# Two attention pieces held between the norm's roots and the up-projection

**Profile.** How to read it: one execution, slowest core, us unless ns; L and a number is a source line. 1 busy time by engine, 2 the same in 40 slices (tenths; PEclk the granted TensorE clock), 3 DMA queues, 4 the chain that set the end, 5 groups by cost and what they waited for, 6 DMA issues and landing times.

```text
span 3356.1 us, 54535 instructions
## 1 busy us (share of the span) xinstructions
PE 3216.6 (96%) x18534; PEld 2424.9 (72%) x18535; DVE 1703.6 (51%) x2588; ACT 1137.6 (34%) x2457; POOL 1579.3 (47%) x1265
## 2 busy tenths in 40 slices
PE   7999999899899899999999999999999999899999
PEld 5777786566566677777777777777777778787777
DVE  4222222488788545535445544444553444666565
ACT  3333333489789433212103312210331220232220
POOL 2322222266566555544445544543654454565553
PEclk9999999899899899999999999999999999999999
DMA  7223211301100457777796767688666765222222
GB/s 273 94 100 117 98 44 37 109 2 52 52 2 14 162 197 253 256 245 260 264 309 214 236 229 245 224 274 293 202 231 228 254 208 159 73 78 76 76 76 82
DMA packets 235494, 536.91 MB, mean 160 GB/s; under 512 B 27600, under 2 KB 57536, under 8 KB 214218
## 3 DMA queue, kind: packets, MB, share of 16 engines
q1 hardware_dynamic: 200072, 354.12, 32.2%
q10 hardware_dynamic: 35137, 179.22, 14.9%
HBM read 498.70 MB, written 34.55 MB: 159 GB/s over the span
## 4 chain that ended last, share of the span: by engine, by line
PE 56%; DVE 6%; issue 2%; DMA 1%; ACT 1%; DVEq 0%; ACTq 0%
PE ff_pB L1689 49%; PE s_pZ L1285 4%; PE s_pO L1299 3%; DVE ff_conv L1981 1%; DVE s_left L1363 1%; DMA ff_w<-in_w_units 1%; PE s_pZ L1291 0%; DVE ff_x L1908 0%; ACT ff_conv L1773 0%; DVE ff_conv L1983 0%; DVE ff_act_in L1997 0%; DVE s_kpage L1974 0%; DVE s_stop L1367 0%; DVE s_kpage L1971 0%; DVE ff_rs L1990 0%
## 5 line engine op out<-in xcount | busy, mean ns | idle before, releaser
L1689 PE MATMUL ff_pB<-ff_act_in,ff_w 128*128 128x256 f32 (+1 forms) x2496 | 617.0, 392 | 22.8 <-ACT ff_act_in L1768 14.6
L1689 PEld LDWEIGHTS ff_pB<-ff_act_in,ff_w 128*128 128x128 f32 x2496 | 475.6, 194 | 134.0 <-issue 45.7
L2037 POOL TENSOR_TENSOR ff_sums<-ff_w 128x512 f32<-128x512 f32 (+1 forms) x152 | 191.4, 1259 | 696.5 <-PE ff_pB L1689 565.8
L1981 DVE SCALAR_TENSOR_TENSOR ff_conv<-ff_raw,k_vecT,ff_conv 128x512 f32<-128x512 f32 x352 | 377.6, 1073 | 91.9 <-ACT ff_raw L1780 85.7
L1908 DVE SCALAR_TENSOR_TENSOR ff_x<-ff_pB,k_mod,ff_x 128x256 f32<-128x256 f32 (+2 forms) x448 | 214.2, 480 | 387.1 <-PE ff_pB L1689 383.7
L1179 POOL TENSOR_TENSOR at_stop<-at_stop,at_left 128x512 f32<-128x512 f32 (+3 forms) x320 | 311.6, 999 | 186.3 <-ACT at_stop L1118 180.3
L1803 ACT ACTIVATE ff_raw<-ff_pB 128x256 f32<-128x256 f32 (+1 forms) x352 | 136.0, 388 | 762.1 <-PE ff_pB L1689 756.8
L1689 PE MATMUL ff_pB<-ff_diff_up,ff_sums 128*128 128x256 f32 (+1 forms) x1600 | 388.0, 384 | 4.2 <-DVE ff_diff_up L1884 4.1
L1957 DVE TENSOR_TENSOR ff_raw<-ff_raw,ff_pB 128x256 f32<-128x256 f32 (+1 forms) x264 | 111.3, 424 | 475.6 <-PE ff_pB L1689 475.6
L1689 PEld LDWEIGHTS ff_pB<-ff_diff_up,ff_sums 128*128 128x128 f32 x1600 | 300.7, 190 | 68.5 <-issue 16.2
L2049 POOL TENSOR_TENSOR ff_raw<-ff_raw,ff_conv 128x512 f32<-128x512 f32 (+1 forms) x88 | 119.3, 1356 | 298.0 <-ACT ff_raw L1786 123.4
(11 more groups left out here) (248 smaller groups left out, 5039.7 us busy)
## 6 DMA issues: line engine op xcount, KB each, us to landing
ff_w<-in_w_units ACTq DMA_DIRECT2D x136, 1024.0 KB, 5.9
s_kpage<-in_cache_k SPq DMA_DIRECT2D x512, 256.0 KB, 4.0
s_vpage<-in_cache_v SPq DMA_DIRECT2D x512, 256.0 KB, 3.1
in_ada<-in_w_ada SPq DMA_DIRECT2D x16, 1024.0 KB, 4.9
ff_w<-in_w_units ACTq DMA_DIRECT2D x16, 768.0 KB, 4.6
in_w<-in_w_in SPq DMA_DIRECT2D x5, 2048.0 KB, 19.9
in_hT<-in_x_cols SPq DMA_DIRECT2D x8, 1024.0 KB, 6.9
wada<-in_w_ada SPq DMA_DIRECT2D x4, 2048.0 KB, 18.2
```

Of the source, the lines that this page charges most:

```text
L1689: last = pe.matmul(into, left[:, kt * P:(kt + 1) * P], right[:, kt, :], start=kt == 0 and p in (1, 2, 5), stop=kt == depth(j) - 1, skip_gr ...
L1981: ins = dve.scalar_tensor_tensor(cv, raw[:, f % 2, half, i:i + CT], tap, cv, ALU.mult, ALU.add)
L2037: pool.tensor_tensor(S3, A11, A21, ALU.subtract).then_inc(sums_ready, 1)
```

**Timings so far.**

- time, median of 3 runs: 3357.39 us (3355.04 to 3358.49)
- the profiled execution: its time / its span: 3357.87 us / 3356.1 us
- TensorE matmul busy: 3216.6 us, 96%
- VectorE / ScalarE / GpSimd busy: 51% / 34% / 47%
- chain that ended last: TensorE, line 1689 (products of `finish_layer`): 49% of the span
- TensorE idle until `modulate` (ScalarE, line 1768), 4 chunks: 14.6 us, longest 4.6 us
- TensorE idle until a difference for UP (VectorE, line 1884), 2 times: 4.1 us, longest 3.1 us

**Computes.**

```python
h = rms_norm(x, norm1_g) * (1 + scale1) + shift1
q, k, v, u, vg = split(h @ w_in)
o_sb  = stick_breaking(q, concat(past_k, k), concat(past_v, v))   # sample: paged cache
o_mlp = chunk_spatial_gate(gelu(u), rms_norm(gelu(vg)))
x  = x + gate1 * (concat(o_sb, o_mlp) @ w_out)                    # OUT
h2 = rms_norm(x, norm2_g) * (1 + scale2) + shift2                 # the norm
up = h2 @ w_up                                                    # UP
g_ff, v_ff = split(causal_conv3(up))
x  = x + gate2 * ((silu(g_ff) * v_ff) @ w_down)                   # DOWN
```

**Patch.** After product 1 of the last OUT unit, `chunk_plan` puts in the pieces that are left ahead of the next SUM, and then holds all pieces until the event `scale` of the second half. Directly behind that event it puts the next two pieces, a SUM and the following SCORE; then the even spreading goes on, and what is due by it is put in at once. Chunks that have no pieces (the last) are as before.

```diff
-    plan, spent, placed = [], 0.0, 0
+
+    plan, spent, placed, held = [], 0.0, 0, False
     for event, cost in events:
         plan.append(event)
         spent += cost
-        while placed < len(pieces) and placed < len(pieces) * spent / total - 1e-6:
+        if pieces and event == ("mul", HALVES - 1, 1):
+            held = True
+            while pieces[placed][1] != SUM:
+                plan.append(("sa",) + pieces[placed])
+                placed += 1
+        if pieces and event == ("scale", 1):
+            held = False
+            for piece in pieces[placed:placed + 2]:
+                plan.append(("sa",) + piece)
+            placed += 2
+        while not held and placed < len(pieces) and placed < len(pieces) * spent / total - 1e-6:
             plan.append(("sa",) + pieces[placed])
             placed += 1
```

**Estimate beforehand.** TensorE was taken to bound the stage. Per chunk 3.7 us won stood against 4 to 6 us lost, the first chunk about even: about 4 us slower in sum, 3361 us, between 3353 and 3369 us.

**After the run.** Run time stayed within half a per cent, up by 0.26%.

The changed kernel takes 3366.24 us (median of 9 runs, 3359.37 to 3373.71) against 3357.39 us (9 runs, 3354.94 to 3358.95). The ratio is 1.0026, with a 95% interval of 1.0017 to 1.0036: slower by about 8.9 us. The profiled execution has a time of 3365.92 us and a span of 3364.2 us.

What follows compares the result with a forecast made beforehand.

Steps and rivals of the forecast that it cites:

- The likeliest case: Whole kernel: time within 0.2% of the kernel before, chance 0.65; slower by over 0.2% had 0.25, faster 0.1.
- The fill pays for itself: Gap at the norm: SUM and SCORE, 1.92 and 1.93 us, leave OUT and fit almost exactly, winning about 3.7 us a chunk.
- the forecast 1 us: First chunk, norm: another 1 us won, because the scan no longer stands ahead of the reciprocal.
- the wait at MOVE: Behind the second UP product: MOVE starts some 9 us after the first UP product, so TensorE idles about 5.5 us.
- The slow restart moves along too: TensorE behind the break at MOVE: 16 matmuls again take 5.38 us instead of 3.62 us.
- The first chunk about even: First chunk: gains and losses about cancel, where per chunk 3.7 us won stand against 4 to 6 us lost.
- The way to the other side: ScalarE's sigmoids come early enough that MOVE's wait stays near 2 us and the fill is kept: 3350 us.

**Why the prediction was right.**

The forecast was: a SUM and a SCORE laid into TensorE's idle time at the norm win 3.7 us a chunk in OUT, and the order behind them gives that back as a wait of TensorE at MOVE, about 4 us slower in sum. The direction, the mechanism and the range (3353 to 3369 us around 3361) held; the measured time is 3366.24 us, 8.9 us above the kernel before. The likeliest case had been a change within 0.2%, and it was 0.26%: the cost was forecast at about half its size, and the range held because it left 8 us on either side.

**Main cause.** The SCORE that was moved into the gap brings its followers with it: its two sigmoids on ScalarE, WEIGH (a scan and a product on VectorE) and MOVE (transposes on TensorE). ScalarE comes to the sigmoids only behind all of `modulate`, 6.5 us after the first up-projection product has started; a table load (1.28 us), the sigmoids, the scan and the product of WEIGH follow, and both MOVE, which stands behind two UP products in TensorE's order, and the UP differences, which stand behind WEIGH in VectorE's order, wait for that chain. TensorE stands 7.55 us at MOVE in each of three chunks. Runs show it from three sides: with only ScalarE's sigmoids moved ahead of the second half of `modulate` the kernel took 3354.0 us; with WEIGH put behind the differences and MOVE behind product 7 of the first UP unit it took 3351.1 us; with only one of these two moves it took 3371.7 us (WEIGH, with 9.4 us at MOVE) and 3365.5 us (MOVE, with 6.5 us at the differences), because the other wait stayed.

**The fill pays for itself.** It was said that nothing in OUT needs the SUM and the SCORE as padding and that they fit into the gap, for 3.7 us a chunk. Right, and a little short: from product 1 of the last OUT unit to the last sums of squares the three chunks take 48.6 us instead of 61.9, 4.4 us a chunk. In the first chunk the reciprocal starts 0.04 us behind the root instead of 1.16 us, the forecast 1 us. Little more was to be had at the norm itself: in the kernel before, product 6 of the first UP unit, the first that needs a difference, already starts 0.05 us after that difference is ready.

**The term that was mis-sized: the wait at MOVE.** It was put at about 5.5 us, with MOVE some 9 us behind the first UP product. Measured are 7.55 and 11.3 us. Of the 2.3 us between 9 and 11.3, 1.6 us is WEIGH: its scan and product took 1.46 and 1.30 us, where the trace before has 0.75 us and, in the line behind the scan, 0.42 us:

```profile
1212.11 0.42 DVE L1367 TENSOR_TENSOR s_stop<-s_stop,s_left 128x256 f32<-128x256 f32 x1
```

Another 0.4 us is the forecast's own sum: 6.5 us to the end of `modulate`, 1.28 for the load, 0.47 for the first sigmoid (the second runs beside the scan), 0.75 and 0.42 add up to 9.4 us, not 9. The rest lies in the steps from one engine to the next.

GpSimd made its weight sums in the microseconds in which WEIGH took so long. Where they didn't overlap, as in the first chunk with WEIGH put behind the differences and MOVE behind product 7, both lines have the old lengths:

```profile
1224.36 0.75 DVE L1363 TENSOR_TENSOR_SCAN s_left<-s_go,s_left 128x256 f32<-128x256 f32 x1
1225.14 0.42 DVE L1367 TENSOR_TENSOR s_stop<-s_stop,s_left 128x256 f32<-128x256 f32 x1
```

By the Trainium skill, "SBUF — State Buffer", section "SBUF: two separate sides", a VectorE instruction with two inputs in SBUF and a GpSimd instruction that reads SBUF lock one port pair against each other, and the one that starts later blocks. The trace agrees: with the change, scan and product each started while a GpSimd instruction ran and ended 0.5 and 0.3 us behind it, in 2.76 us against 1.17 us together. No run moved GpSimd's sums alone.

**"The slow restart moves along too."** Right: in the second chunk the 16 matmuls behind the old gap took 6.41 us; with the change they take 3.72 us, and the 16 behind MOVE take 5.71 us instead of 3.62.

**"The first chunk about even."** Wrong by the same term: from product 1 of its last OUT unit to product 6 of its second UP unit it takes 50.82 us instead of 49.03.

**The way to the other side** was that the sigmoids come early enough, for 3350 us. They don't come early in this order; put between the two halves of `modulate`, they halved the wait to 3.8 us and gave 3354.0 us.

What stays open: the changed kernel's 9 runs spread over 14 us and the 9 runs of the kernel before over 4, but 22 runs of the kernel before, taken with the experiments, spread over 11. In the profiles the length of the slow restart differs from chunk to chunk and kernel to kernel (5.1 to 6.4 us for the same 16 matmuls); that this makes the spread was not shown.

**What to carry to other kernels.**

When a piece of a pipeline is moved into a gap, follow its consumers through the in-order list of every engine: what counts is where the first engine that has to wait for them stands, and here that was 7.55 us of wait a chunk for 3.85 us of fill. A gap at a norm has a chain of its own behind it: with the same SUM and SCORE in the gap, WEIGH behind the differences and MOVE behind product 7, the best order tried, 13 us less in OUT became 5.8 us. The next wait (2.95 us a chunk at the differences) and the slow restart behind it took the rest. Take the price of an instruction from a stretch where the same neighbours are busy.

**What the runs showed of the hardware.**

In the three chunks with pieces, a slow stretch of TensorE came behind every break of 2.7 to 9.4 us at the norm, with granted clocks of 0.57 to 0.68 of 2.4 GHz, as the mean over 5.2 to 6.4 us, where they were read. With only the SUM moved into the gap, the break there was 1.44 us in two chunks, and the next 16 matmuls took 3.69 us, without a slow stretch. There it came behind the next wait, 2.78 us at the differences, and lay partly behind the first product: 2.54 us for its 8 matmuls, then 3.02 us for a SUM that takes 1.92 us elsewhere. The length of the break alone doesn't decide it: in the last chunk of the kernel before, TensorE stood 3.42 us, ran 32 matmuls in 10.18 us, stood 3.05 us at the differences, and then took 2.10 and 2.00 us for the next products of 8, no slower than those that follow them. So a break that is moved or shortened may hand its price on to the next wait: in the three chunks with pieces the slow stretch went away at the gap only where the break there did or fell to 1.44 us, and each time it came back behind a later wait.
